# Mixture of experts in one fused layer: seven small experts in groups of four instead of fourteen in pairs

## The edit

Seven experts instead of fourteen are small. Rounds 2 to 29 become seven groups of four with the second of each group small (rounds 3, 7, ... 27) in place of fourteen alternating pairs (small at 3, 5, ... 29). The table is filled accordingly: the largest 22 of the 29 sorted experts are found in three steps of eight, the smallest seven in one. The loops of ScalarE and VectorE have four rounds in their body; TensorE's rounds are written out instead of looped when no extra rounds are needed. The functions that compute a full or a small round are as before.

```diff
-SMALLS, FIRST_SMALL, PAIR = 14, 3, 64
-SIZE_BASE = EXPERTS * 128.0 * SEQ
+GROUP, SMALLS, FIRST_SMALL, PAIR = 4, 7, 3, 64
...
 # ScalarE
-            with act.Fori(FIRST_SMALL + 2, EXPERTS - 1, 2) as b:
-                copy_act(b - 1)
-                expert_out(b - 2, small=True)
-                swish(b, small=True)
-                copy_act(b, small=True)
-                expert_out(b - 1)
-                swish(b + 1)
+            with act.Fori(2, 2 + GROUP * SMALLS, GROUP) as b:
+                for c in range(GROUP):
+                    copy_act(b + c - 1, small=c == 2)
+                    expert_out(b + c - 2, small=c == 3)
+                    swish(b + c, small=c == 1)
...
 # VectorE, the table of experts (cut)
-            own.then(dve.max(others[0:1, 8:16], key[1]))
+            own.then(dve.max(others[0:1, 8:16], key[2]))
+            own.then(dve.scalar_tensor_tensor(out=key[1], in0=key[2], scalar=others[0:1, 15:16], in1=key[2],
+                                              op0=ALU.is_lt, op1=ALU.mult))
+            own.then(dve.max(others[0:1, 16:24], key[1]))
...
 # VectorE, rounds
-            with dve.Fori(FIRST_SMALL, EXPERTS - 1, 2) as b:
-                turn_over(b, small=True)
-                turn_over(b + 1)
+            with dve.Fori(2, 2 + GROUP * SMALLS, GROUP) as b:
+                for c in range(GROUP):
+                    turn_over(b + c, small=c == 1)
+            turn_over(EXPERTS - 2)
...
 # TensorE
-            def pair(b):
-
-                round_of(b, small=True)
-                round_of(b + 1, small_behind=True)
+            def place(b, c):
+                round_of(b, small=c == 1, small_behind=c == 2)
...
-                round_of(2)
-                with pe.Fori(FIRST_SMALL, EXPERTS - 1, 2) as b:
-                    pair(b)
+                if again:
+                    with pe.Fori(2, 2 + GROUP * SMALLS, GROUP) as b:
+                        for c in range(GROUP):
+                            place(b + c, c)
+                else:
+                    for b in range(2, 2 + GROUP * SMALLS):
+                        place(b, (b - 2) % GROUP)
+                round_of(EXPERTS - 2)
```

More of the change, by code:

```diff
@@ L351, in build @@
         by_size = at(RT, 3, EXPERTS, extra=26 * P)
-        smallest, others = at(RT, 16, extra=26 * P + 96), at(RT, 16, extra=26 * P + 112)
-        small_at = arena[:, kb(RT) + 27 * P:kb(RT) + 27 * P + 16].bitcast(U32)
-        small_of, other_of = at(RT, 16, extra=27 * P + 16), at(RT, 16, extra=27 * P + 32)
+        smallest, others = at(RT, 8, extra=26 * P + 96), at(RT, 24, extra=26 * P + 104)
+        small_at = arena[:, kb(RT) + 27 * P:kb(RT) + 27 * P + 8].bitcast(U32)
+        small_of, other_of = at(RT, 8, extra=27 * P + 8), at(RT, 24, extra=27 * P + 16)
         slot_hot = at(MOE_AT + 25, TT * TOPK * CAP // 2).bitcast(F16).rearrange("p (n s) -> p n s", s=CAP)
@@ L1196, in _ @@
             swish(1)
[L1197 to L1205, removed]
-            with act.Fori(FIRST_SMALL + 2, EXPERTS - 1, 2) as b:
-                copy_act(b - 1)
-                expert_out(b - 2, small=True)
-                swish(b, small=True)
-                copy_act(b, small=True)
-                expert_out(b - 1)
-                swish(b + 1)
+            with act.Fori(2, 2 + GROUP * SMALLS, GROUP) as b:
[3 more added lines that the diff above has]
+                    swish(b + c, small=c == 1)
+            copy_act(EXPERTS - 3)
+            expert_out(EXPERTS - 4)
+            swish(EXPERTS - 2)
             copy_act(EXPERTS - 2)
-            expert_out(EXPERTS - 3, small=True)
+            expert_out(EXPERTS - 3)
             act.wait_ge(w_pg_landed, 16 * 4)
@@ L1830, in _ @@
             key = [by_size[0:1, i, sorted_of] for i in range(3)]
[L1831 to L1836, removed]
@@ L1837, in _ @@
-            own.then(dve.max(smallest[0:1, 8:16], key[1]))
+            own.then(dve.scalar_tensor_tensor(out=key[0], in0=last[0:1, 0, sorted_of], scalar=-float(EXPERTS * P),
+                                              in1=iota_far[0:1, sorted_of], op0=ALU.mult, op1=ALU.add))
+            own.then(dve.max(smallest[0:1], key[0]))
             own.then(dve.scalar_tensor_tensor(out=owner[0:1, 31:32], in0=smallest[0:1, SMALLS - 1:SMALLS],
-                                              scalar=SIZE_BASE - float(EXPERTS * P * PAIR + P),
-                                              in1=inc[0:1, EXPERTS - 1:EXPERTS], op0=ALU.is_lt, op1=ALU.add))
+                                              scalar=-float(EXPERTS * P * PAIR + P), in1=inc[0:1, EXPERTS - 1:EXPERTS],
+                                              op0=ALU.is_lt, op1=ALU.add))
@@ L1841, in _ @@
             dve.tensor_copy(control[:, FLAG:FLAG + 1], owner[0:1, 31:32]).then_inc(tables_ready, 1)
-            own.mark(dve.max_index(small_at[0:1, 8:16], smallest[0:1, 8:16], key[1]))
-            own.then(dve.scalar_tensor_tensor(out=key[2], in0=key[0], scalar=smallest[0:1, SMALLS - 1:SMALLS],
+            own.mark(dve.max_index(small_at[0:1], smallest[0:1], key[0]))
+            own.then(dve.scalar_tensor_tensor(out=key[1], in0=key[0], scalar=smallest[0:1, SMALLS - 1:SMALLS],
                                               in1=iota_far[0:1, sorted_of], op0=ALU.is_lt, op1=ALU.mult))
@@ L1847, in _ @@
             own.mark(dve.tensor_copy(small_of[0:1], small_at[0:1]))
-            own.then(dve.max(others[0:1, 0:8], key[2]))
+            own.then(dve.max(others[0:1, 0:8], key[1]))
             own.mark(dve.tensor_scalar(small_of[0:1], small_of[0:1], 2.0, None, ALU.add))
-            own.then(dve.scalar_tensor_tensor(out=key[1], in0=key[2], scalar=others[0:1, 7:8], in1=key[2],
+            own.then(dve.scalar_tensor_tensor(out=key[2], in0=key[1], scalar=others[0:1, 7:8], in1=key[1],
                                               op0=ALU.is_lt, op1=ALU.mult))
-            own.then(dve.max(others[0:1, 8:16], key[1]))
+            own.then(dve.max(others[0:1, 8:16], key[2]))
@@ L1853, in _ @@
+            own.then(dve.scalar_tensor_tensor(out=key[1], in0=key[2], scalar=others[0:1, 15:16], in1=key[2],
+                                              op0=ALU.is_lt, op1=ALU.mult))
+            own.then(dve.max(others[0:1, 16:24], key[1]))
             own.then(dve.tensor_scalar(other_of[0:1], others[0:1], -1.0 / P, float(EXPERTS - 1), ALU.mult, ALU.add))
-            dve.tensor_copy(control[:, 2:4 + 2 * SMALLS].rearrange("o (q c) -> o q c", c=2)[:, :, 0],
-                            other_of[0:1, 0:SMALLS + 1])
@@ L1856, in _ @@
-            dve.tensor_copy(control[:, FIRST_SMALL:FIRST_SMALL + 2 * SMALLS].rearrange("o (q c) -> o q c", c=2)[:, :, 0],
-                            small_of[0:1, 0:SMALLS])
+            by_group = control[:, 4:4 + GROUP * SMALLS].rearrange("o (q c) -> o q c", c=GROUP)
+            dve.tensor_copy(by_group[:, :, 0:3], other_of[0:1, 0:21].rearrange("o (q c) -> o q c", c=3))
+            dve.tensor_copy(control[:, 2:3], other_of[0:1, 21:22])
+            dve.tensor_copy(control[:, FIRST_SMALL:FIRST_SMALL + GROUP * SMALLS].rearrange(
+                "o (q c) -> o q c", c=GROUP)[:, :, 0], small_of[0:1, 0:SMALLS])
@@ L1920, in _ @@
             turn_over(1)
-            turn_over(2)
-            with dve.Fori(FIRST_SMALL, EXPERTS - 1, 2) as b:
-                turn_over(b, small=True)
-                turn_over(b + 1)
+            with dve.Fori(2, 2 + GROUP * SMALLS, GROUP) as b:
+                for c in range(GROUP):
+                    turn_over(b + c, small=c == 1)
+            turn_over(EXPERTS - 2)
             take_u(EXPERTS - 1)
```

## What the kernel has to compute

```python
def moe_ffn(h, router_w, router_b, w_up, b_up, w_down, b_down):
    logits = (tok @ router_w + router_b).astype(jnp.float32)
    top_vals, top_idx = lax.top_k(logits, TOP_K)
    gate_w = jax.nn.softmax(top_vals, axis=-1)
    ...
    gu = lax.ragged_dot(x_sorted, w_up, group_sizes) + b_up[e_sorted]
    g, u = gu[:, :D_EXPERT], gu[:, D_EXPERT:]
    g = jnp.minimum(g, SWIGLU_LIMIT)
    u = jnp.clip(u, -SWIGLU_LIMIT, SWIGLU_LIMIT)
    act = (u + 1.0) * (g * jax.nn.sigmoid(SWIGLU_ALPHA * g))
    out = lax.ragged_dot(act, w_down, group_sizes) + b_down[e_sorted]
    out = out * gate_w.reshape(-1)[order][:, None].astype(out.dtype)
    y = jax.ops.segment_sum(out, token_of, num_segments=n_tok)
```

## Baseline

| | before |
|---|---|
| median of 3 runs (lowest, highest) | 1943.54 us (1942.37, 1943.83) |
| the profiled execution's own time; its span in the trace | 1943.83 us; 1942.1 us |
| TensorE busy, share of the span | 1834.7 us, 94% |
| VectorE, ScalarE, GpSimd busy | 705.4, 473.3, 102.7 us |
| read from HBM, written | 497.79 MB, 19.60 MB |
| rate in the expert stage, from the slices at 850 to 1850 us | 325 to 426 GB/s, mostly about 424 |
| chain that ended last | TensorE 78%, DMA 15%, all of it up weights |
| TensorE's idle time put down to up weights | 57.9 us, 41 times, at most 2.0 us |
| instruction queues | 0.69 and 0.14 MB |

### Profiler output for the unedited kernel

The page is one execution under the profiler, slowest core; times in us unless marked ns, Lnnn a source line. Parts: engine busy times, 40 slices in busy tenths (PEclk is TensorE's granted clock), DMA queues, the critical chain, the costliest instruction groups (busy, mean ns, idle before and its releaser), DMA issues.

```text
span 1942.1 us, 34521 instructions
## 1 busy us (share of the span) xinstructions
PE 1834.7 (94%) x14020; PEld 1082.8 (56%) x14020; DVE 705.4 (36%) x1106; ACT 473.3 (24%) x729; POOL 102.7 (5%) x137
## 2 busy tenths in 40 slices
PE   6999999999999999989999988998899899988998
PEld 4777788888888888843444332333233333333346
DVE  5666768887765345361000000000000000000056
ACT  3444443525435233220110000101000000000036
POOL 2000001001020000000000000000000000000030
PEclk9999999999999999999999999999999999999999
DMA  4333322222222443289999999999999999999962
GB/s 130 87 87 101 95 76 66 65 65 65 65 66 65 124 137 108 111 325 383 403 421 426 423 426 425 426 423 425 425 423 424 421 416 408 413 424 414 377 238 98
DMA packets 170945, 509.87 MB, mean 263 GB/s; under 512 B 14293, under 2 KB 124838, under 8 KB 138118
## 3 DMA queue, kind: packets, MB, share of 16 engines
q1 hardware_dynamic: 154480, 474.67, 62.5%
q10 hardware_dynamic: 9494, 17.58, 2.7%
q0 software_dynamic: 6912, 16.79, 2.4%
HBM read 497.79 MB, written 19.60 MB: 266 GB/s over the span
## 4 chain that ended last, share of the span: by engine, by line
PE 78%; DMA 15%; DVE 4%; ACT 2%; issue 1%; ACTq 0%; DVEq 0%; SPq 0%
PE psum L2026 74%; DMA arena<-in_w_up 15%; PE psum L2417 1%; PE psum L2426 1%; DVE arena L1445 1%; PE psum L2088 0%; PE psum L2196 0%; PE psum L2156 0%; ACT w_hi L817 0%; PE psum L2141 0%; DVE w_lo L1329 0%; DVE arena L1513 0%; DVE arena L1359 0%; DVE arena L1424 0%; PE psum L2057 0%
## 5 line engine op out<-in xcount | busy, mean ns | idle before, releaser
L2026 PE MATMUL psum<-arena 128*32 128x512 f32 (+3 forms) x9344 | 987.1, 540 | 69.7 <-DMA arena<-in_w_up 57.9
L2026 PEld LDWEIGHTS psum<-arena 128*32 128x32 f32 (+2 forms) x9344 | 388.3, 117 | 617.5 <-issue 429.4
L1879 DVE TENSOR_SCALAR arena<-psum 128x768 f32<-128x768 f32 (+1 forms) x32 | 26.9, 841 | 909.7 <-ACT arena L1142 909.7
L2026 PE MATMUL psum<-h_hi,w_hi 128*128 128x512 f32 x640 | 258.7, 404 | 1.3 <-DVE w_lo L1329 1.3
L2026 PE MATMUL psum<-h_hi,w_lo 128*128 128x512 f32 x640 | 249.8, 390 | 0.0
L2026 PE MATMUL psum<-h_lo,w_hi 128*128 128x512 f32 x640 | 249.4, 390 | 0.0
L1329 DVE TENSOR_TENSOR w_lo<-arena,w_hi 128x1024 fp32r<-128x1024 f32 x104 | 135.6, 1305 | 187.6 <-ACT w_hi L817 186.6
L1142 ACT ACTIVATE arena<-psum 128x768 f32<-128x768 f32 (+1 forms) x32 | 23.0, 717 | 577.5 <-PE psum L2026 577.5
L2026 PEld LDWEIGHTS psum<-h_hi,w_hi 128*128 128x128 f32 x640 | 120.3, 188 | 34.0 <-issue 8.4
L2026 PEld LDWEIGHTS psum<-h_lo,w_hi 128*128 128x128 f32 x640 | 120.3, 188 | 26.4 <-issue 2.9
L2026 PEld LDWEIGHTS psum<-h_hi,w_lo 128*128 128x128 f32 x640 | 120.1, 188 | 25.9
(11 more groups left out here) (383 smaller groups left out, 1614.9 us busy)
## 6 DMA issues: line engine op xcount, KB each, us to landing
arena<-in_w_up SPq DMA_DIRECT2D x128, 2048.0 KB, 25.7
arena<-in_w_down SPq DMA_DIRECT2D x128, 1024.0 KB, 26.0
arena<-in_w_in SPq DMA_DIRECT2D x80, 512.0 KB, 3.8
arena<-in_w_ssd_branch SPq DMA_DIRECT2D x16, 512.0 KB, 4.1
y_dram<-arena ACTq DMA_DIRECT2D x17, 288.0 KB, 6.7
y_dram<-arena ACTq DMA_DIRECT2D x8, 512.0 KB, 4.0
arena<-in_w_attn_branch SPq DMA_DIRECT2D x8, 512.0 KB, 3.9
arena<-in_w_out SPq DMA_DIRECT2D x8, 512.0 KB, 4.4
```

The lines of the kernel that those rows point to most:

```text
L1879: dve.tensor_scalar(u_sb[:, 0:n], up_psum[:, 0:n, 1, :], 1.0 + LIMIT, 1.0 - LIMIT, ALU.min, ALU.max).then_inc(u_ready, 1)
L2026: return pe.matmul(o, l, r, start=start, stop=stop)
```

## A guess before measuring

TensorE and saturated DMA bound the expert stage; the later path wins: TensorE +4.4 us, weights 1.7 + 3.5 + 2.2 = +7.4, perhaps 2.0 for code. Taking +7 as some traffic may hide gave 1950.5 us, range 1946.5 to 1957.

## Measured

Change in run time: +0.51%.

The changed kernel took 1953.81 us (median of 5 runs, 1950.76 to 1954.93) against 1943.54 us: 10.3 us slower, ratio 1.0051 with a 95% interval of 1.0037 to 1.0065. The range held it; the forecast of +7 us was 3 us short.

A forecast was written before the change was run, and what follows sets the result against it.

The forecast's parts named there:

- The part that is work: Expert stage, path of TensorE alone: 125.4 us per group of four; expert 31 at 1857.9 instead of 1853.53, +4.4 us.
- The part that is weights: Path of the DMA-paced weights from expert 29's up: +7.4 us, perhaps 2.0 us more for code; taken as +7.
- the longer stores: Seven expert output stores grow by 128 KB each: 0.9 MB, 2.2 us at 424 GB/s.
- the code of the written-out rounds: Instruction reads for TensorE's unrolled rounds may add as much again as the page's 0.83 MB, 2.0 us.
- the terms of work: Expert 29, now full, behind the DMA-paced weights: last quarter of its up 1.7 us longer, its down 3.5 us.
- the discount: Weights path: +7 us taken, below its terms with code included, as part of the added traffic may hide.
- the added traffic: Extra DMA bytes in the expert stage: longer stores 2.2 us, and perhaps code of unrolled rounds 2.0 us.
- The loop: TensorE's loop over pairs: removing it returns nothing, as the stretch shows no gap at its turn.
- The strongest way to not slower: Expert stage: added traffic hides, TensorE's group 0.3 us shorter than summed; about +2.5 us, 1946 us; same 0.15.

## Afterwards

### Why the forecast had the direction and most of the size

**The main cause.** Making seven small experts full adds 72 us of work to TensorE, and the kernel before had almost as much idle time to put it in. With half of the weight bytes left out, so that TensorE waits for none, the kernel before took 1874.59 us and the changed one 1946.81. With all the bytes they took 1943.5 and 1953.8. So the kernel before spent 69 us waiting for weights, inside its small rounds (some 30 us each from expert 9 on, 23.5 with half of the bytes, while a full one took 34.0 in both), and the change filled these waits with work: TensorE's idle time for up weights fell from 57.9 us in the trace to 3.5, and in the stretch from 1200 to 1300 us its busy time rose from 90.9 to 100.0 us. The measured 10.3 us are the 72.2 us of work, less the 69.0 us of waits in the kernel before, plus 7.0 us by which the changed kernel is still longer with all the bytes than with half of them.

**The part that is work: right.** The prediction summed 10.4 us for each swap of a small expert for a full one and 125.4 us for a group of four rounds; the trace after has 125.44. It put the end of expert 31's up 4.4 us later by work alone. From the end of expert 2's up to that of expert 31's lie 907.58 us before, 912.1 in the changed kernel with half of the bytes: 4.5 us.

**The part that is weights: right in kind, too small.** A group needs 125.4 us of TensorE. The weights of four experts came every 127.6 us in the kernel before, once they set the pace (637.8 us from expert 9 to expert 29, for 20 experts). So TensorE, which starts with weights in hand, loses only some 2 us a group, runs out of them at expert 25 instead of expert 9, and then waits again, 5.1 us to the end. The prediction worked this out from the other end: expert 29's up ends with the weights, its last quarter takes 1.7 us longer now, its down 3.5, the longer stores 2.2, and the code of the written-out rounds perhaps 2.0. That is 9.4, from which it took 7, because part of the traffic might hide. Expert 31 came 9.1 us later, in these parts: the third quarter of expert 29's up weights was at hand 3.7 us later (1782.78 us instead of 1779.04), from there the up took 1.8 us longer (its last two quarters without a wait, so it no longer ended with the weights), and from its end to that of expert 31's up it is 3.5 more. So the terms of work were right, and the discount was the mistake: the sum held 4.2 us for the added traffic, the forecast left 1.8 of them, and the weights came 3.7 late. For the stores a run shows the price: with every store made twice the kernel before took 1966.06 instead of 1943.43 us, 2.2 us a MB, so the 0.92 MB of longer stores are 2.0 us by this estimate, with nothing hidden. In that run 8.8 MB more of stores pushed out 7.6 MB of weights between 900 and 1780 us. The Trainium skill states in "DMA: Bandwidth & Descriptors", section "Issuing engines are not separate DMA queues", that transfers issued from different engines run on the same 16 DMA engines and interleave. This case agrees, by the same two figures: SyncE issues the weights and ScalarE the stores.

**The code: priced too high, and its share stays open.** The prediction priced the code of written-out rounds at 2.0 us. Written out, the pairs of the kernel before took 1942.74 us instead of 1942.76, with 0.92 MB more code in the stage; at most 1.6 us fit the interval. So of the 3.7 us by which the weights are late the stores explain at most 2.0, and the other 1.7 or more have no shown cause. The trace of the changed kernel would let the code count in full: between 900 and 1780 us the weights are 1.77 MB fewer than before, the stores 0.78 and the code 1.04 MB more. But with the pairs written out, 0.92 MB more code went with only 0.19 MB fewer weights. Nor can single traces settle 2 us: with the pairs written out expert 29 came 2.6 us earlier than in the trace of the kernel before, 1.7 of them at expert 2 already, though the medians of the two kernels are the same. That the full sum of 9.4 us lies so near to 9.1 is therefore in part luck. Where the small expert stands in the group was tried as well (last instead of second, 1950.86 us), without a clear answer, since it also slowed the weights at the start.

**The loop: right for the pair, and a step was left out.** The prediction said that taking away TensorE's loop returns nothing, as there is no gap at the turn of the loop over pairs. That holds, by the same 1942.74 us. But the prediction didn't ask what a loop over groups of four would have done: with it the changed kernel took 1994.33 us, 40.5 more. At each of its six turns TensorE stood still for 5.2 us and then ran 7.6 us at a granted clock of 0.69, where it had 1.00 before the gap. The writing out, which looks like a detail of the change, is what keeps it at 10 us instead of 51. A pair is 591 matmuls and 587 weight loads in a stretch of the trace, 1,178 together, a group 2,659. The pair's loop reads no code between 1100 and 1780 us; the group's reads 1.29 MB between 900 and 1780, and one packet of it in each of the six gaps. So the gap looks like a wait for code. That is argued from these figures; no run changed the length of the body alone.

The Trainium skill, "Runtime: NRT & Kernel Launch", section "Instruction fetch mechanics", states that TensorE's instruction memory holds 2,048 instructions, and that a taken branch whose target isn't at hand has to wait for a fetch. Both loops agree with that size: the pair's body (1,178) has no gap and reads no code in the middle of the stage, the group's (2,659) has a gap with a read of code at every turn. By the window of two blocks of 256 instructions that the section names for such branches, the pair's loop would have had to wait too. Here the trace decides: it did not wait.

**The rest.** Between expert 31 and the end of the span lie 88.6 us before and 90.2 after. Nothing was changed there, and over all traces of this case, with the same code behind the stage, it is 88.6 to 92.4; the 1.6 us are not explained further.

**The strongest way to not slower**, as the prediction put it, asked for a group 0.3 us shorter than summed, and for added traffic that hides. The group was as summed (125.44 us), and the weights came 3.7 us late.

### What to carry to other kernels

Where two limits stand close together (here 57.5 us of TensorE and 63.8 us of weights for a pair), idle time is spare room: 72 us of work more cost 10 us. Sum both limits over the whole stage, find where the one that starts with a reserve runs out of it, and add in full what stands behind the last wait, above all bytes that share the saturated DMA engines. A loop on TensorE was free here with the body of a pair and cost 7.7 us a turn with the body of a group: count the matmuls and weight loads before a body is doubled, and look for gaps at its turns.

### What the runs showed of the hardware

- A loop body of 1,178 matmuls and weight loads turned without a gap; with one of 2,659 TensorE stood still 5.2 us at each turn, with one 16 KB packet of code read inside each gap, and had a granted clock of 0.69 for the 7.6 us behind it, 7.7 us a turn in all.
- Stores of 10.35 MB beside a saturated stream of weights cost 22.6 us, 2.2 us a MB, while 0.92 MB of code read beside the same stream cost at most 1.6 us (ratio 1.0000, 0.9991 to 1.0008).
